# Reading the 256-token operands by halves, and PEER's value and up products in one interleaved stream

**Trace summary.** One profiled execution on the slowest core, in us unless ns is written; L12 is line 12 of the kernel. 1 busy time (PEld: TensorE's weight loads), 2 busy tenths in 40 slices (PEclk: granted clock), 3 DMA queues, 4 the chain that ended last, 5 costly groups with the idle time before them and its releaser, 6 DMA issues.

```text
span 2985.5 us, 53529 instructions
## 1 busy us (share of the span) xinstructions
PE 2961.6 (99%) x22650; PEld 2836.5 (95%) x22650; DVE 2184.5 (73%) x3491; ACT 1606.8 (54%) x2397; POOL 255.3 (9%) x233
## 2 busy tenths in 40 slices
PE   9999999999999999999999999999999999999999
PEld 9999999999999999999999998889999999999987
DVE  6877787876788746799755557776769985555676
ACT  5575654566545446555555555556545565555554
POOL 0010001000100001650000000000048000000000
PEclk9999999999999999999999999999999999999999
DMA  7773477775277544547876667655455688666673
GB/s 245 273 254 112 177 265 266 270 265 198 85 250 273 208 172 156 182 171 266 301 252 226 213 226 240 233 197 198 165 176 183 219 302 270 226 226 214 237 242 138
DMA packets 153693, 654.61 MB, mean 219 GB/s; under 512 B 10508, under 2 KB 77648, under 8 KB 78960
## 3 DMA queue, kind: packets, MB, share of 16 engines
q1 hardware_dynamic: 97744, 584.99, 55.3%
q10 hardware_dynamic: 55296, 64.76, 6.4%
q0 software_dynamic: 416, 1.45, 0.1%
HBM read 616.55 MB, written 34.61 MB: 218 GB/s over the span
## 4 chain that ended last, share of the span: by engine, by line
PE 90%; DVE 7%; ACT 1%; DMA 1%; issue 0%; DVEq 0%; ACTq 0%
PE ps L604 18%; PE ps L606 18%; PE ps L605 18%; PE ps L610 8%; PE ps L609 8%; PE ps L611 8%; PE ps L1076 2%; DVE w_lo L1605 2%; PE ps L803 2%; PE ps L680 1%; PE ps L681 1%; PE ps L683 1%; DMA raw<-in_ffn_gu 1%; PE ps L661 1%; PE ps L655 1%; PE ps L656 1%
## 5 line engine op out<-in xcount | busy, mean ns | idle before, releaser
L1605 DVE TENSOR_TENSOR w_lo<-raw,w_hi 128x1024 fp32r<-128x1024 f32 x933 | 1138.4, 1228 | 536.7 <-ACT w_hi L1147 535.6
L1147 ACT ACTIVATE w_hi<-raw 128x1024 fp32r<-128x1024 f32 x1000 | 1049.2, 1055 | 607.5 <-PE ps L606 347.3
L604 PE MATMUL ps<-h_hi,w_hi 128*128 128x256 f32 x4240 | 1185.8, 280 | 4.1 <-DVE w_lo L1605 3.9
L605 PE MATMUL ps<-h_lo,w_hi 128*128 128x256 f32 x4240 | 1175.8, 277 | 0.0
L606 PE MATMUL ps<-h_hi,w_lo 128*128 128x256 f32 x4240 | 1175.6, 277 | 0.0
L604 PEld LDWEIGHTS ps<-h_hi,w_hi 128*128 128x128 f32 x4240 | 797.3, 188 | 9.4 <-issue 5.6
L605 PEld LDWEIGHTS ps<-h_lo,w_hi 128*128 128x128 f32 x4240 | 799.4, 189 | 2.0 <-issue 0.2
L606 PEld LDWEIGHTS ps<-h_hi,w_lo 128*128 128x128 f32 x4240 | 797.3, 188 | 0.0
L610 PE MATMUL ps<-w_lo,at 128*128 128x512 f32 x1024 | 388.1, 379 | 0.0
L611 PE MATMUL ps<-w_hi,at 128*128 128x512 f32 x1024 | 388.1, 379 | 0.0
L609 PE MATMUL ps<-w_hi,at 128*128 128x512 f32 x1024 | 388.0, 379 | 0.0
(11 more groups left out here) (286 smaller groups left out, 3181.8 us busy)
## 6 DMA issues: line engine op xcount, KB each, us to landing
raw<-in_peer_u SPq DMA_DIRECT2D x128, 1024.0 KB, 4.8
raw<-in_peer_v SPq DMA_DIRECT2D x128, 1024.0 KB, 4.8
raw<-in_ffn_gu SPq DMA_DIRECT2D x87, 1024.0 KB, 4.9
raw<-in_ada_w SPq DMA_DIRECT2D x48, 1024.0 KB, 5.1
raw<-in_ffn_down SPq DMA_DIRECT2D x44, 1024.0 KB, 4.9
gates<-at ACTq DMA_DIRECT2D x32, 1024.0 KB, 5.8
at<-gates ACTq DMA_DIRECT2D x24, 1024.0 KB, 6.1
raw<-in_w_in SPq DMA_DIRECT2D x16, 1024.0 KB, 4.9
```

The costliest lines, as they stand in the source:

```text
L604: e.matmul(o, lhs[0], rhs[0], start=start, stop=False)
L605: e.matmul(o, lhs[0], rhs[1], start=False, stop=False)
L1147: e.activation(whi[:, u % NPAIR, :], raw(k, half), ACT.Copy).then_inc(hi_done.hit(u), 1)
L1605: e.tensor_tensor(wlo[:, m % NPAIR, :], raw(k, half), whi[:, m % NPAIR, :].bitcast(FP), ALU.subtract).then_inc(w_lo_dve.hit(m), 1)
```

**Starting point.**

- Time, median of 3 runs: 2989.15 us (2985.22 to 2990.47)
- Profiled execution: its own time / span: 2987.27 us / 2985.5 us
- TensorE matmul busy: 2961.6 us (99%), 22650 matmuls
- TensorE weight load busy: 2836.5 us (95%), 22650 loads
- VectorE busy: 2184.5 us (73%)
- ScalarE busy: 1606.8 us (54%)
- Granted TensorE clock: 0.997
- TensorE's share of the chain that ended last: 90%

**Task.**

```
def swiglu(h, w_gate, w_up, w_down):
    return (jax.nn.silu(h @ w_gate) * (h @ w_up)) @ w_down

def peer_ffn(...):          # for each token, its 128 chosen experts
    ...
        u = expert_u[idx]
        a = jax.nn.gelu(jnp.einsum('tkd,td->tk', u, xb)) * g
        return jnp.einsum('tk,tkd->td', a, expert_v[idx])
```

**Change tried.** It does three things. Each stream of 256 tokens is read by halves (token 0, 128, 1, 129, ...) in `project`, `project_pairs`, `out_project` and the output product of `mixer`; the result lies in PSUM in that order, and the ScalarE and VectorE operations that take it out read it with a stride of two elements. In PEER's 31 mixed rounds, one value unit and one up unit are interleaved matmul by matmul: one of 512 columns, then two of 256. And the halves of these units are laid so in memory that one 1 MB load brings one value unit and one up unit, not two of a kind.

```diff
@@ weight_order
-        for i in range(64):
-            add(("peer_v", l), v, 1, "v", i)
-            if i + NPAIRS < 64:
-                add(("peer_u", l), u, 1, "v", i + NPAIRS)
+        for i in range(2 * (64 - NPAIRS)):
+            add_both(("peer_v", l), i, ("peer_u", l), i + 2 * NPAIRS, a["peer_vu"][l][i])
+        add(("peer_v", l), v, NPAIRS, "v", 64 - NPAIRS, 64 - NPAIRS)
@@ views, beside by_halves(t) = t.rearrange("p (a b) -> p b a", a=2)
+        def as_halves(t):
+            return t.rearrange("p z (a b) -> p z a b", a=2)
+        def from_halves(b):
+            return b.rearrange("p (z b a) -> p z a b", a=2, b=T // 2)
@@ TensorE: project, and likewise project_pairs, out_project, mixer
-            def h_part(k, cols_=slice(0, T)):
-                return hh_[:, k, cols_], hl_[:, k, cols_]
+            def h_part(k):
+                return by_halves(hh_[:, k, :]), by_halves(hl_[:, k, :])
@@ TensorE: peer
+                def values_and_unit(n, e2):
+                    v, u = 2 * n + e2, 2 * (n + NPAIRS) + e2
...
+                    vh, vl = weights(gv)
+                    w.wait_ge(p_lo_done, p_lo_done(l, v))
+                    uh, ul = weights(gu)
+                    def value(k, lhs, rhs, start=False):
+                        c, tt = slice(k // 2 * 512, (k // 2 + 1) * 512), slice(k % 2 * 128, (k % 2 + 1) * 128)
+                        return e.matmul(acc[k], lhs[:, tt], by_halves(rhs[:, c]), start=start, stop=False, skip_group_check=True)
+                    def up(k, lhs, rhs, start=False, stop=False):
+                        return e.matmul(o, lhs[:, k * 128:(k + 1) * 128], by_halves(rhs[:, k, :]), start=start, stop=stop, skip_group_check=True)
+                    for k in range(4):
+                        value(k, p_hi[i], vh, v == 0)
+                        up(2 * k, uh, hh_, k == 0)
+                        up(2 * k, uh, hl_)
+                        value(k, p_hi[i], vl)
+                        up(2 * k, ul, hh_)
+                        up(2 * k + 1, uh, hh_)
+                        t = value(k, p_lo[i], vh)
+                        if k == 3:
+                            t.then_inc(used.hit(gv), 1)
+                        up(2 * k + 1, uh, hl_)
+                        t = up(2 * k + 1, ul, hh_, stop=k == 3)
+                    t.then_inc(used.hit(gu), 1)
...
-                for n in range(64):
+                for n in range(64 - NPAIRS):
+                    for e2 in range(2):
+                        values_and_unit(n, e2)
+                for n in range(64 - NPAIRS, 64):
@@ ScalarE and VectorE: what reads the results, for example
-                    e.activation(R[:, i:i + 2, :].rearrange("p a b -> p (a b)"), bank["u", l, n], ACT.Gelu_apprx_tanh).then_inc(u_done.hit(l, n), 1)
+                    e.activation(as_halves(R[:, i:i + 2, :]), from_halves(bank["u", l, n]), ACT.Gelu_apprx_tanh).then_inc(u_done.hit(l, n), 1)
-                    e.tensor_tensor(sg[f % 2], b3, rr.unsqueeze(1).broadcast_to([128, 2, T]), ALU.mult).then_inc(gu_scaled.hit(c, f), 1)
+                    e.tensor_tensor(as_halves(sg[f % 2]), from_halves(bank["gu", c, f]), as_halves(one(rr).broadcast_to([128, 2, T])), ALU.mult).then_inc(gu_scaled.hit(c, f), 1)
```

More of the change, by code:

```diff
@@ L114, in weight_order, with add @@
     order, first, n = [], {}, 0
-    def add(key, src, count, lo="v", n0=0):
+    def add(key, src, count, lo="v", n0=0, at=0):
         nonlocal n
@@ L119, in add, with add_both @@
             first.setdefault(key, n) if n0 == 0 and i == 0 else None
-            order.append((src[i], lo, n))
+            order.append((src[i - at], lo, n))
             place[key, 2 * i], place[key, 2 * i + 1] = n, n + 1
             n += 2
+    def add_both(key, i, key2, i2, src):
+        nonlocal n
+        order.append((src, "v", n))
+        place[key, i], place[key2, i2] = n, n + 1
+        n += 2
     place = {}
@@ L219, in build, with by_halves, one @@
         sum_bank = psum[7]
+        def by_halves(t):
+            return t.rearrange("p (a b) -> p b a", a=2)
+        def as_halves(t):
+            return t.rearrange("p z (a b) -> p z a b", a=2)
+        def from_halves(b):
+            return b.rearrange("p (z b a) -> p z a b", a=2, b=T // 2)
+        def one(t):
+            return t.unsqueeze(1)
         def col(name, l=0):
@@ L654, in project_pairs @@
                             s = slice(half * T, (half + 1) * T)
-                            e.matmul(o[:, s], wh[:, c], hh_[:, k, :], start=k == 0 and half == 0, stop=False, skip_group_check=True)
-                            e.matmul(o[:, s], wl[:, c], hh_[:, k, :], start=False, stop=False, skip_group_check=True)
+                            e.matmul(o[:, s], wh[:, c], by_halves(hh_[:, k, :]), start=k == 0 and half == 0, stop=False, skip_group_check=True)
+                            e.matmul(o[:, s], wl[:, c], by_halves(hh_[:, k, :]), start=False, stop=False, skip_group_check=True)
                         w.wait_ge(h_lo, h_lo(q, k))
@@ L660, in project_pairs @@
                             wh, wl = weights(g)
-                            t = e.matmul(o[:, half * T:(half + 1) * T], wh[:, c], hl_[:, k, :], start=False, stop=k == KT - 1, skip_group_check=True)
+                            t = e.matmul(o[:, half * T:(half + 1) * T], wh[:, c], by_halves(hl_[:, k, :]), start=False, stop=k == KT - 1, skip_group_check=True)
                             if k == KT - 1:
                                 t.then_inc(used.hit(g), 1)
-            def by_halves(t):
-                return t.rearrange("p (a b) -> p b a", a=2)
             def project_rows(q, key, n, r, name, between=None, b=None):
@@ L788, in ffn @@
                         scale_row(q)
-                out_project(q + 1, (f"{which}_down", l), 22, lambda i: (a_hi[:, i, :], a_lo[:, i, :]),
+                out_project(q + 1, (f"{which}_down", l), 22, lambda i: (by_halves(a_hi[:, i, :]), by_halves(a_lo[:, i, :])),
                             lambda i: (a_lo_done, a_lo_done(c, i)), c, last=c == 3)
@@ L906, in mixer @@
                         c = slice(m * 128, (m + 1) * 128)
-                        t = loose(acc[m // 2][:, m % 2 * T:(m % 2 + 1) * T], (wh[:, c], wl[:, c]), (cat_hi[:, 4 + p, :], cat_lo[:, 4 + p, :]),
+                        t = loose(acc[m // 2][:, m % 2 * T:(m % 2 + 1) * T], (wh[:, c], wl[:, c]), (by_halves(cat_hi[:, 4 + p, :]), by_halves(cat_lo[:, 4 + p, :])),
                                   p == 0 and m % 2 == 0, False)
@@ L922, in mixer @@
                             w.wait_ge(cat_lo_done, cat_lo_done(l, 4 + k))
-                            t = loose(acc[n][:, m % 2 * T:(m % 2 + 1) * T], (wh[:, c], wl[:, c]), (cat_hi[:, k, :], cat_lo[:, k, :]), False, k == 3)
+                            t = loose(acc[n][:, m % 2 * T:(m % 2 + 1) * T], (wh[:, c], wl[:, c]), (by_halves(cat_hi[:, k, :]), by_halves(cat_lo[:, k, :])), False, k == 3)
                     t.then_inc(used.hit(g), 1)
@@ L979, in retention @@
                         attend(ATTEND[n])
-                out_project(q + 1, "ret_out", 16, lambda i: (rc_hi[:, i, :], rc_lo[:, i, :]),
+                out_project(q + 1, "ret_out", 16, lambda i: (by_halves(rc_hi[:, i, :]), by_halves(rc_lo[:, i, :])),
                             lambda i: (rcat_lo, rcat_lo(i // 4, i % 4 // 2)))
@@ L1012, in sgu @@
                     z_tiles(n)
-                out_project(q + 1, "sgu_out", 24, lambda c: (z_hi[:, c, :].rearrange("p (a b) -> p a b", a=2), z_lo[:, :, c * 128:(c + 1) * 128]),
+                out_project(q + 1, "sgu_out", 24, lambda c: (by_halves(z_hi[:, c, :]), z_lo[:, :, c * 128:(c + 1) * 128].rearrange("p a b -> p b a")),
                             lambda c: (z_lo_done, z_lo_done(c)), first={4: lambda: z_tiles(10), 8: lambda: z_tiles(11)}, joint=2)
@@ L1049, in key_scores @@
                     t.then_inc(psc_done.hit(l, n), 1)
+                def values_and_unit(n, e2):
+                    v, u = 2 * n + e2, 2 * (n + NPAIRS) + e2
+                    gv, gu = unit[("peer_v", l), v], unit[("peer_u", l), u]
+                    i = v % 4
+                    if e2 == 0:
+                        u_bank[0] = take(ub, ("u", l, n + NPAIRS))
+                    o = u_bank[0][:, e2 * T:(e2 + 1) * T]
+                    vh, vl = weights(gv)
[19 more added lines that the diff above has]
+                    t.then_inc(used.hit(gu), 1)
                 project_pairs(q, ("peer_q", l), 0, outs)
@@ L1105, in peer @@
                             t.then_inc(used.hit(g), 1)
-                    if n + NPAIRS < 64:
-                        u_pair(n + NPAIRS)
                 for m in range(KT):
@@ L1290, in mixer @@
                     w.wait_ge(*unit_after(("w_in", l), 8 + 2 * i + 1))
-                    e.activation(msqa[i].rearrange("p a b -> p (a b)"), bank["qk", l, i], ACT.Square).then_inc(qk_sq.hit(l, i), 1)
+                    e.activation(as_halves(msqa[i]), from_halves(bank["qk", l, i]), ACT.Square).then_inc(qk_sq.hit(l, i), 1)
```

(48 more changed lines are left out.)

**Forecast.** TensorE, 99% busy, was taken to bound the kernel almost everywhere, as matmul count times pace. Halves were to gain 10 us of a possible 18 to 27, with interleaving and splits adding nothing: 2979 us, range 2925 to 2998 us.

**After the run.** The edit cost 0.93% of the run time.

The changed kernel takes 3015.85 us (median of 4 runs, 3013.48 to 3019.87) against 2988.85 us before (median of 4): 1.0093 times as long, 95% interval 1.0076 to 1.0111. It is 27.0 us slower. The profiled execution's span is 3015.9 us, at a granted clock of 0.996.

A forecast was written before the change was run, and what follows sets the result against it.

The forecast's parts named there:

- The step that failed: Mixed PEER rounds: about 5.3 us of TensorE per interleaved step against about 3.5 us of splits, so later slot release shouldn't show.
- the prediction's own sum: Splits of an interleaved step's two units in PEER: about 3.5 us, from 1.06 and twice 1.23 us.
- The way to a slower kernel that was named: PEER: joint release makes TensorE wait some 0.3 us in each of 124 steps; with dearer strided reads, 3026 us.
- Strided reads of PSUM: Taking out results read by halves: these reads lie beside TensorE except at the ends of stages.
- The pace of 256-column matmuls: 16,704 matmuls: 1.1 to 1.6 ns each above the load floor, 18 to 27 us; a little under half taken, 10 us.
- the floor that was read: TensorE: one 4-byte 128x128 weight load after another, 112.2 ns each, read from eight two-column matmuls and the long one behind.
- the large rival: 256-column matmuls: a load can run two ahead, or straight reads slow; up to 78 us gained, near 2911 us.
- That interleaving changes the order but not the sum: Interleaved 512, 256, 256 in PEER: same TensorE sum if only one load runs ahead; only the 512's following load is hidden.

The follow-up runs named there:

- run 128: The kernel before, with only the first 128 of 256 tokens streamed in seven of the eight contraction blocks of each projection: one run of 3054.09 us.

**Why the prediction was wrong.**

The prediction was 2979 us, a gain of 10; the kernel came out 27.0 us slower, outside the range of 2925 to 2998 us. A mixed round of PEER takes two steps, each of one value unit and one up unit, so it needs four split units of weights. **The main cause is a new wait of TensorE, 0.87 us in 60 of the 62 mixed rounds of PEER, because ScalarE and VectorE split the fourth unit of a round too late.** With that split moved ahead of the GELU and the gate products, and nothing else, the changed kernel took 2961.25 us, 0.9903 of the kernel before: the 60 waits were gone, and 54.6 us came back.

- **The step that failed: "An interleaved step takes about 5.3 us of TensorE, and its two units need about 3.5 us of splits ... so the later release of slots should not show".** The 5.3 us and the length of the splits were right. What was left out is what the in-order engines do between the two splits. After a round ends, ScalarE splits one unit, then does the GELU of the finished up pair, waits for VectorE's gate product, makes the high parts of that product, and only then splits the fourth unit, the second up unit. From the end of the round to the end of its low part 5.9 us pass (1699.5 to 1705.45 us), not 3.5, and TensorE wants the unit after 5.3 us. In the kernel before, the order is the same and 4.3 us are in hand: the low part is ready 3.6 us after the round began, and two value units (12 starts of 215.8 ns each) and one up unit (24 of 113.8 ns), 7.9 us, lie before its use. The change took this from both sides. Interleaving brought the first use forward by 2.6 us. And the later release of a slot, which "should not show", did: the split ahead of the GELU, which used to end before the round began, now begins only there, and the last low part comes 2.3 us later. No run separates the two. With the last split put first, both low parts were ready 3.5 us after a round began, the prediction's own sum.
- **The way to a slower kernel that was named was right in part.** It said that the joint release of a value and an up unit makes TensorE wait, 0.3 us in each of 124 steps, which with dearer strided reads gives 3026 us. The wait was 0.87 us in nearly every second step, the later release is a part of it, and the same release with the splits in another order cost nothing. Strided reads of PSUM cost nothing: the GELU of an up pair took 591 ns against 600 ns, the scaling in the FFN 684 ns against 683 ns.
- **The pace of 256-column matmuls was right in its mechanism and too small in its size.** The limit was read as one weight load after another, 112.2 ns, and a little under half of the way there was forecast, 0.6 ns and 10 us. It came the whole way and 0.6 ns below the floor that was read, from 113.3 to 111.6 ns, about 28 us over 16,704 matmuls. With halves alone, without interleaving, the kernel took 2960.31 us, 28.7 us less than before. That excludes the large rival, 109.1 ns from start to start and 78 us. That columns are not the limit was shown by streaming 128 of the 256 tokens in most blocks: the starts were 111.7 ns apart. What is left as the limit is the load of the weights. Why a straight read adds 1.7 ns to it is open. The Trainium skill, "TensorE: Matmul & The Clock Gate", section "LDWEIGHTS (loading the stationary operand)", puts a load at the number of columns over 1.2 in ns, 106.7 for 128. The 111.7 ns measured from start to start lie 5.0 ns above that. Its section "Back-to-back issue gap" gives 262 cycles for 256 columns, which is an estimate of 109.2 ns by the matmul alone. The runs agree in so far as the slower of the two, the load, is what shows.
- **That interleaving changes the order but not the sum held with halves, and not without.** Interleaved and read by halves, three matmuls took 439 ns, the sum of their kinds. Interleaved and read straight they took 453 ns, where the sum is 442; that kernel took 3046.2 us.

Together: 48 us lost in the mixed rounds, 5 us at the heads of their stages, 23 us gained outside them. The slowdown is one misplaced split that hides a good change.

**What to carry to other kernels.**

When a product is interleaved with another, each of its operands is wanted earlier: write down for every buffer when it is first used in the new order, and when the engines that fill it reach it in theirs, with everything that stands between. Ask too when each buffer comes free in the new order, since the fill and all that stands behind it start no sooner. A sum of the fills' durations shows neither. Here the order of the consumer was changed, and that of the producers had to follow. And test the parts of a change apart: here one part is worth 1% and the other, once mended, nothing.

**What the runs showed of the hardware.**

- With 4-byte 128x128 weight tiles, each used for one matmul, the starts in a row of 128-column matmuls were 111.7 ns apart at full clock, and in a row of 256-column matmuls read by halves too. A row of 256 columns read straight gives 113.3 ns. Why the order of reading matters beside a load was not tried.
- Straight 256-column reads between 512-column reads by halves took 118.5 ns each. Read by halves, a group of one 512-column and two 256-column matmuls took 439 ns, the sum of their paces among their own kind. The kernel before shows the dearer straight reads as well, 118 ns for the first five behind a row of 512-column matmuls. The cause is open.
- Reading PSUM with a stride of two float32 elements cost ScalarE and VectorE nothing (591 against 600 ns, 684 against 683 ns, 512 elements a partition).
- With 128-column matmuls at the start of the kernel the granted clock fell from 1.00 to 0.50 at about 13 us, where TensorE was busy for 1.64 us of two, and stayed there to 163 us, though TensorE was busy all the time from 20 us on (10.00 of 10.00 us). With 256-column matmuls it was 1.00 from 30 us on. Later in the same run 128-column matmuls ran at 1.00 as well (165 to 170 us). The cause is open.
